# Moving the split of the next phase's first weight block behind a gate step on VectorE, in a two-layer decoder trunk

## The chip, the cores and the metric

The kernel runs on one core of one Trainium2 chip. The metric is device time in microseconds (us) of one execution, as the median of several runs.

## The reference

One inference step of a two-layer trunk: 1024 prompt tokens and 8 decode tokens, width 1024, all in float32. Layer 0 is a chunked gMLP mixer. Layer 1 is attention with a forget term, 16 heads of 64. The change lies in the first part of layer 1:

```python
p = xs @ kv_w + kv_b            # k, v of the prompt; logf = log_sigmoid(...)
p = h @ w_in + b_in             # q = p[..., :FA_WIDTH]; z = p[..., FA_WIDTH:]
logits = einsum('nqhd,nkhd->nhqk', q, k) * HEAD_DIM**-0.5
decay = c_q[..., :, None] - c_k[..., None, :]          # c = cumsum(logf)
p = softmax(where(causal, logits + decay, -inf))
o = einsum('nhqk,nkhd->nqhd', p, v)
f = (o * silu(z)) @ w_out + b_out
```

## The kernel before

**Precision.** Every large product is made of three matmuls (`three`, L1671 to L1673): each operand is split into a high part (a copy rounded to fp32r) and a low part (the operand less its high part), and low weights by high data, high weights by low data and high by high are added up in PSUM. For a weight block of 128x1024, ScalarE (ACT) makes `w_hi` and VectorE (DVE) makes `w_lo` by one subtraction (`lo`, L1027, or `lo_scaled`, L1032, called through `split_lo(j, q)`); each counts up the semaphore `lo_ready`. TensorE's (PE's) first matmul of a block has `w_lo` as its weights.

**Phases.** Layer 1 runs in eight phases j = 0 to 7, one for every pair of heads. Each needs four weight blocks q = 0 to 3 (k, q, v and z of the pair), each worked off by PE in 16 steps of three matmuls (`step(j, q, n)`, half = n // 8). The work is woven by hand: phase j on PE holds blocks 2 and 3 of its own pair, all its attention, and blocks 0 and 1 of pair j+1. In `phase` of the TensorE program `steps(a, b)` numbers the 64 steps of the phase: 0 to 15 are block 2, 16 to 31 block 3, and 32 to 47 are block 0 of the next pair. Step 32 waits for `lo_ready` of that block and for `z_evac(j, 0)`, which frees its PSUM bank. In the last phase PE makes no steps past 31.

**Attention.** First the largest logit of each query is found: PE writes `peak(j, 0)` to `peak(j, 7)` (L1970, L1971) and DVE reduces each (`peak`, L1401). `peak(j, 6)` on PE waits for the reduction of `peak(j, 5)`, not for `split_lo`. Then come 12 chunks c of 128 keys by up to 512 queries, two heads each. PE makes `scores(j, c)` (L1997, L1998), DVE adds the decay and mask (`exponents(j, c)`, L1443, with `mask_block`, L1425), ACT exponentiates (L925) and rounds (L927), GpSimd (POOL) subtracts (`p_low(j, c)`, L531) to get `p_lo`, and PE makes `values(j, c)` (L2016 to L2018). In between, DVE moves the z block out of PSUM (`z_evac`, L1338), and applies its tanh (`z_gate`, L1344).

**The order on PE around step 32** is, by hand:

```python
steps(29, 32); values(j, 0); scores(j, 2)
steps(32, 33); values(j, 1)
steps(33, 35); scores(j, 3)
steps(35, 37); values(j, 2)
```

Every engine works off its instructions in order, so whatever stands behind a waiting instruction waits too. `sample_rows` of block 0 at step 35 waits for `z_evac(j, 1)`; `scores(j, 3)` waits for `exponents(j, 1)`.

Of the kernel before, what the change touches and what calls it, by code (L numbers as in the profile page):

```python
# [61 lines left out]
def wait(eng, sem, value):  # L62

    if isinstance(value, int) and value <= 0:
        return
    eng.wait_ge(sem, value)


def settle(eng, sem):

    eng.sem_inc(sem, 1)


def trunk(nc, units, w_ada0, w_ada, c_t, x_t, cols_d, ws_t, bs_row, ln_rows, table, cache_k, cache_v, cache_f,
          y_out, ys_out, k_out, v_out, f_out, kqv_s_out, vn_out):
    ctx = ExitStack()
    with ctx:
        sems = {}

        def S(name):  # L80
            if name not in sems:
                sems[name] = ctx.enter_context(nc.semaphore(name))
            return sems[name]
# [194 lines left out]
        def chunk(c):  # L278

            half, kt = (0, c) if c < 4 else (1, c - 4)  # L280
            return half, kt, (kt - 4 * half) * P if kt >= 4 * half else 0, (c + half) % 2, kt >= 4 * half
# [733 lines left out]
        def _(dve):  # L1015
# [234 lines left out]
            def split_lo(j, q):  # L1250
                (lo_scaled if q in SCALED else lo)(U_B + 4 * j + q, (U_B + q) % 2)
# [61 lines left out]
            def take_samples(j, q):  # L1313

                dve.wait_ge(S("mm"), 12 * j + 3 * q + 1)
                settle(dve, S("settled"))
                v.tensor_copy(samp[:, :], bank(1)[:, 0:P]).then_inc(S("samp_ready"), 1)

            def evac_s(j, q):

                kind = KIND[q]
                dve.wait_ge(S("samp_fold"), 4 * j + q + 1)
                v.tensor_scalar(kqvzS[:, kind, j, :], bank(1)[:, P:P + 9], col_at("b_kqvz", kind * KB + j), None, ALU.add)\
                    .then_inc(S("ev_s"), 1)
                if q == 3:
                    dve.wait_ge(S("ev_s"), 4 * j + 4)
                    wait(dve, S("z_th2"), 2 * j)
                    v.tensor_scalar(hbz2[:, :], kqvzS[:, 3, j, 8:9], 0.5, None, ALU.mult).then_inc(S("hbz_ready"), 1)
# [11 lines left out]
            def z_gate(j, half):  # L1340

                cs = slice(half * HALF, half * HALF + HALF)
                dve.wait_ge(S("zs_done"), 4 * j + 2 * half + 1)
                v.scalar_tensor_tensor(y2T[:, j, cs], zth[:, half, :], 1.0, y2T[:, j, cs], ALU.add, ALU.mult)\  # L1344
                    .then_inc(S("zs_done"), 1)
# [8 lines left out]
            def kq_low(j, n):  # L1354

                tile, src = ((KA, kf), (QA, qf))[n]
                for h in range(2):
                    rows, other = slice(h * HD, (h + 1) * HD), slice((1 - h) * HD, (2 - h) * HD)
                    dve.wait_ge(S("kq_hi"), 4 * j + 2 * n + h + 1)
                    settle(dve, S("settled"))  # L1360
                    v.tensor_tensor(tile[other, h, :], src[rows, :], tile[rows, h, :].bitcast(F32), ALU.subtract)\
                        .then_inc(S("kq_lo"), 1)
# [42 lines left out]
            def peak_round(j, half):  # L1405
                dve.wait_ge(S("nl_ready"), 16 * j + 8 * half + 8)
                if half == 1:
                    dve.wait_ge(S("b_done"), 2 * j + 1)
                for h in range(2):
                    v.tensor_tensor(md[:, h, :].rearrange("p (t q) -> p t q", t=4), over(ident[:, :], 4),  # L1410
                                    wide(nmin[:, h, 4 * half:4 * half + 4], P), ALU.mult).then_inc(S("nr_ready"), 1)

            def key_decay(j):
                wait(dve, S("arg_ready"), 24 * j)
                src = ccol[:, 2 * j:2 * j + 2, :] if isinstance(j, int) else ccol[:, bass.ds(2 * j, 2), :]
                v.tensor_copy(cph[:, :, :], src).then_inc(S("cph_in"), 1)

            def mask_block(j, c):

                half, kt, off, slot, diag = chunk(c)  # L1420
                if kt == 0:
                    dve.wait_ge(S("mb_ready"), 2 * j + 1)
                else:
                    dve.wait_ge(S("arg_ready"), 24 * j + 2 * c)
                v.tensor_tensor(mb[:, :, off:off + P], mb[:, :, off:off + P], over(maskb[:, :], 2), ALU.add)\  # L1425
                    .then_inc(S("mb_masked"), 1)

            def exponents(j, c):
                half, kt, off, slot, diag = chunk(c)
                if c == 0:  # L1430
                    mask_block(j, 0)
                if diag:
                    dve.wait_ge(S("mb_masked"), 8 * j + kt + 1)
                for h in range(2):
                    r = (2 * c + h) % 4
                    dve.wait_ge(S("s_done"), 24 * j + 2 * c + h + 1)
                    wait(dve, S("pv_done"), 24 * j + 2 * c + h - 3)
                    if c in (0, 4) and h == 0:
                        dve.wait_ge(S("mb_ready"), 2 * j + half + 1)
                    if c == 0 and h == 0:  # L1440
                        dve.wait_ge(S("cph_in"), j + 1)
                    settle(dve, S("settled"))
                    v.scalar_tensor_tensor(parg[:, r, off:HALF], ps[1 + slot][:, h, off:HALF], cph[:, h, kt:kt + 1],  # L1443
                                           mb[:, h, off:HALF], ALU.add, ALU.add).then_inc(S("arg_ready"), 1)
                if c in (0, 1, 2, 7, 8, 9, 10):
                    mask_block(j, c + 1)

            def gate_o(j, half):

                cs = slice(half * HALF, half * HALF + HALF)  # L1450
                dve.wait_ge(S("pv_done"), 24 * j + 8 + 16 * half)
                dve.wait_ge(S("zs_done"), 4 * j + 4)
                settle(dve, S("settled"))
                v.tensor_tensor(y2T[0:HD, j, cs], bank(6)[0:HD, :], y2T[0:HD, j, cs], ALU.mult)
                v.tensor_tensor(y2T[HD:P, j, cs], bank(7)[HD:P, :], y2T[HD:P, j, cs], ALU.mult).then_inc(S("o_step"), 1)
# [24 lines left out]
            def phase(j, more):  # L1480
                later = not isinstance(j, int) or j > 0
                take_samples(j, 2)
                kq_low(j, 1)
                evac_s(j, 2)
                if later:
                    gate_o(j - 1, 1)
                key_decay(j)
                peak(j, 0)
                peak(j, 1)
                split_lo(j, 3)  # L1490
                peak(j, 2)
                peak(j, 3)
                peak_round(j, 0)
                if later:
                    invert(j - 1, 1, 0)
                peak(j, 4)
                peak(j, 5)
                take_samples(j, 3)
                split_lo(j + 1, 0)
                peak(j, 6)  # L1500
                evac_s(j, 3)
                v_lo(j)
                peak(j, 7)
                peak_round(j, 1)
                exponents(j, 0)
                z_evac(j, 0)
                exponents(j, 1)
                z_gate(j, 0)
                exponents(j, 2)
                z_evac(j, 1)  # L1510
                exponents(j, 3)
                if more:
                    take_samples(j + 1, 0)
                z_gate(j, 1)
                if later:
                    invert(j - 1, 1, 1)
                if more:
                    evac_s(j + 1, 0)
                else:
                    tok(1, qtok1, 0)  # L1520
                if later:
                    divide_o(j - 1, 1)
                exponents(j, 4)
                gate_o(j, 0)
                exponents(j, 5)
                invert(j, 0, 0)
                exponents(j, 6)
                if more:
                    split_lo(j + 1, 1)
                invert(j, 0, 1)  # L1530
                exponents(j, 7)
                divide_o(j, 0)
                if more:
                    take_samples(j + 1, 1)
                exponents(j, 8)
                if more:
                    evac_s(j + 1, 1)
                    split_lo(j + 1, 2)
                else:
                    score(0)  # L1540
                exponents(j, 9)
                if not more:
                    score(1)
                exponents(j, 10)
                if not more:
                    score(2)
                exponents(j, 11)
                if more:
                    kq_low(j + 1, 0)
# [722 lines left out]
```

## Time and profile before

| | |
|---|---|
| three runs | 1801.84, 1806.63, 1806.03 us, median 1806.03 |
| the profiled execution | 1801.84 us, its span 1800.4 us |
| PE busy | 1664.9 us, 92% |
| DVE busy | 1007.8 us, 56% |
| ACT busy | 624.2 us, 35% |
| POOL busy | 419.1 us, 23% |
| phases 0 to 7 | from 964 to about 1604 us of the span |

The span is the time from the first to the last instruction of the profiled execution; 1.4 us of its time lie outside it. A phase's start is taken here from the one instruction `cph<-ccol` (L1416) that DVE runs in each.

### The profile page before, as it was taken

Reading aid. Unit: us, or ns where it says so; the run is one execution under the profiler, and the core shown is the slowest. Engines: PE = TensorE matmul, PEld = TensorE weight load, DVE = VectorE, ACT = ScalarE, POOL = GpSimd, SP = SyncE. Lnnn points to the kernel's source line nnn. Section 1 sums busy time; section 2 is a strip of 40 time slices with the busy share of each in tenths; the row PEclk is TensorE's granted clock in tenths of the full one; section 3 lists DMA queues with packets and bytes.
Section 4 is the critical chain, followed back from the end, with each engine's and each line's share of the span. In section 5 each row is a group of like instructions: output and inputs, shape, how many; then the busy total and the mean of one; then the engine's idle time right before and its main releaser. Section 6 shows DMA issues by size and latency. Waiting matters only on the chain.

```text
span 1800.4 us, 27937 instructions
## 1 busy us (share of the span) xinstructions
PE 1664.9 (92%) x10096; PEld 1441.9 (80%) x10096; DVE 1007.8 (56%) x1567; ACT 624.2 (35%) x980; POOL 419.1 (23%) x432
## 2 busy tenths in 40 slices
PE   6999989999999989999669999999999999968975
PEld 4899989999999989999547878777777778746742
DVE  3433353343433345235626676867676776889875
ACT  2312221211212135234413646364554646361121
POOL 0000011011101100001310625243342525254221
PEclk8999999999999999999869999999999999979986
DMA  8111022221222212234213122211222121248767
GB/s 354 36 47 47 35 74 80 88 77 68 93 82 74 79 58 88 98 121 146 87 50 100 42 83 61 68 58 58 70 68 60 58 82 35 73 143 281 249 236 302
DMA packets 50191, 180.45 MB, mean 100 GB/s; under 512 B 6522, under 2 KB 8186, under 8 KB 48850
## 3 DMA queue, kind: packets, MB, share of 16 engines
q1 hardware_dynamic: 31650, 116.11, 19.0%
q0 software_dynamic: 18480, 63.53, 9.8%
q8 instruction: 38, 0.62, 0.1%
q14 instruction: 23, 0.19, 0.0%
HBM read 154.07 MB, written 17.15 MB: 95 GB/s over the span
## 4 chain that ended last, share of the span: by engine, by line
PE 75%; DVE 11%; issue 4%; ACT 3%; DMA 3%; POOL 2%; POOLq 0%; SPq 0%; DVEq 0%; ACTq 0%
PE bank L1671 20%; PE bank L1673 18%; PE bank L1672 18%; PE bank L2016 2%; PE bank L1970 2%; PE bank L2018 2%; PE bank L2017 2%; PE bank L1803 2%; DVE pages L1384 1%; PE bank L1998 1%; PE bank L1997 1%; DMA fsw<-units 1%; POOL p_lo L531 1%; DVE bank L1401 1%; DVE scol L1387 1%
## 5 line engine op out<-in xcount | busy, mean ns | idle before, releaser
L1671 PE MATMUL bank<-h_hi,w_lo 128*128 128x344 f32 x1152 | 374.6, 325 | 9.9 <-DVE h_lo L1069 8.7
L1672 PE MATMUL bank<-h_lo,w_hi 128*128 128x344 f32 x1152 | 368.9, 320 | 0.0
L1673 PE MATMUL bank<-h_hi,w_hi 128*128 128x344 f32 x1152 | 368.7, 320 | 0.0
L531 POOL TENSOR_TENSOR p_lo<-parg,p_hi 128x512 fp32r<-128x512 f32 (+1 forms) x192 | 214.1, 1132 | 168.2 <-ACT p_hi L927 167.7
L1671 PE MATMUL bank<-x_hi,w_lo 128*128 128x512 f32 x528 | 223.1, 422 | 8.5 <-POOL x_lo L485 6.7
L1671 PEld LDWEIGHTS bank<-h_hi,w_lo 128*128 128x128 f32 x1152 | 217.6, 189 | 14.9 <-issue 12.3
L1672 PEld LDWEIGHTS bank<-h_lo,w_hi 128*128 128x128 f32 x1152 | 217.8, 189 | 0.2 <-issue 0.2
L1673 PEld LDWEIGHTS bank<-h_hi,w_hi 128*128 128x128 f32 x1152 | 217.6, 189 | 0.0
L1672 PE MATMUL bank<-x_lo,w_hi 128*128 128x512 f32 x528 | 210.9, 400 | 0.0
L1673 PE MATMUL bank<-x_hi,w_hi 128*128 128x512 f32 x528 | 210.8, 399 | 0.0
L1671 PE MATMUL bank<-y_hi,w_lo 128*128 128x320 f32 (+2 forms) x512 | 179.3, 350 | 26.1 <-DVE w_lo L1027 14.5
L1027 DVE TENSOR_TENSOR w_lo<-raw,w_hi 128x1024 fp32r<-128x1024 f32 x105 | 144.4, 1375 | 73.7 <-ACT w_hi L671 72.4
L1672 PE MATMUL bank<-y_lo,w_hi 128*128 128x320 f32 (+2 forms) x512 | 176.1, 344 | 0.0
L1673 PE MATMUL bank<-y_hi,w_hi 128*128 128x320 f32 (+2 forms) x512 | 176.0, 344 | 0.0
L467 POOL TENSOR_TENSOR vcur<-V,vr 128x1024 f32<-128x1024 f32 x16 | 31.1, 1944 | 521.7 <-PE bank L1803 318.0
L1443 DVE SCALAR_TENSOR_TENSOR parg<-bank,cph,mb 128x512 f32<-128x512 f32 (+1 forms) x192 | 109.0, 609 | 64.3 <-PE bank L1998 60.9
L925 ACT ACTIVATE parg<-parg 128x512 f32<-128x512 f32 (+1 forms) x192 | 98.9, 515 | 118.3 <-DVE parg L1443 118.1
L671 ACT ACTIVATE w_hi<-raw 128x1024 fp32r<-128x1024 f32 x105 | 111.1, 1058 | 57.7 <-PE bank L1673 51.1
L1671 PEld LDWEIGHTS bank<-y_hi,w_lo 128*128 128x128 f32 x512 | 98.8, 193 | 36.3 <-issue 18.0
L1671 PEld LDWEIGHTS bank<-x_hi,w_lo 128*128 128x128 f32 x528 | 101.9, 193 | 31.8 <-issue 7.6
L1673 PEld LDWEIGHTS bank<-x_hi,w_hi 128*128 128x128 f32 x528 | 101.0, 191 | 24.2
L1672 PEld LDWEIGHTS bank<-x_lo,w_hi 128*128 128x128 f32 x528 | 101.8, 193 | 15.6
(297 smaller groups left out, 2649.5 us busy)
## 6 DMA issues: line engine op xcount, KB each, us to landing
raw<-units SPq DMA_DIRECT2D x121, 512.0 KB, 3.3
ada_ring<-w_ada SPq DMA_DIRECT2D x32, 512.0 KB, 3.2
pages<-cache_k POOLq DMA_DIRECT2D x32, 512.0 KB, 5.1
pages<-cache_v POOLq DMA_DIRECT2D x32, 512.0 KB, 7.5
ada_first<-w_ada SPq DMA_DIRECT2D x8, 1024.0 KB, 15.0
ckb<-scr_c POOLq DMA_DIRECT2D x16, 512.0 KB, 4.4
KX<-KA SPq DMA_DIRECT2D x32, 256.0 KB, 4.3
xT<-x_t SPq DMA_DIRECT2D x2, 2064.0 KB, 23.3
```

Of the source, the lines that this page charges most:

```text
L531: g.tensor_tensor(p_lo[:, r, off:HALF], parg[:, r, off:HALF], p_hi[:, r, off:HALF].bitcast(F32), ALU.subtract).then_inc(S("p_ready"), 1)
L671: A(w_hi[:, slot, :, :], raw[:, slot, :, :], ACT.Copy).then_inc(S("hi_ready"), 1)
L925: A(parg[:, r, off:HALF], parg[:, r, off:HALF], ACT.Exp, scale=SCALE).then_inc(S("p_exp"), 1)
L1027: v.tensor_tensor(w_lo[:, slot, :, :], raw[:, slot, :, :], w_hi[:, slot, :, :].bitcast(F32), ALU.subtract)\
L1443: v.scalar_tensor_tensor(parg[:, r, off:HALF], ps[1 + slot][:, h, off:HALF], cph[:, h, kt:kt + 1], mb[:, h, off:HALF], ALU.add, ALU.add).t ...
L1671: mm(out, lhs_lo, rhs_hi, start=first, stop=False)
L1672: mm(out, lhs_hi, rhs_lo, start=False, stop=False)
L1673: return mm(out, lhs_hi, rhs_hi, start=False, stop=last)
L1803: last = mm(pair(3)[:, t * P:(t + 1) * P], vcur[:, t, :], rhs, start=True, stop=True)
L1970: mm(out[:, ks], QA[:, h, qs], KA[:, h, ks], start=True, stop=ks.stop < (qt + 1) * P)
L2016: mm(out, v_block(0, kt, h), p_hi[:, r, off:HALF], start=kt == 0, stop=False)
L2017: mm(out, v_block(0, kt, h), p_lo[:, r, off:HALF], start=False, stop=False)
```

## The change

On DVE, `split_lo(j + 1, 0)`, which makes `w_lo` of block 0 of the next pair, is moved from its place between `take_samples(j, 3)` and the reduction of `peak(j, 6)` to a place behind `z_gate(j, 0)` and ahead of `exponents(j, 2)`. It is in the program of every phase. No other engine's program is changed, and no instruction is added or removed.

```diff
@@ -1496,7 +1496,6 @@
                 peak(j, 4)
                 peak(j, 5)
                 take_samples(j, 3)
-                split_lo(j + 1, 0)
                 peak(j, 6)
                 evac_s(j, 3)
                 v_lo(j)
@@ -1506,6 +1505,7 @@
                 z_evac(j, 0)
                 exponents(j, 1)
                 z_gate(j, 0)
+                split_lo(j + 1, 0)
                 exponents(j, 2)
                 z_evac(j, 1)
                 exponents(j, 3)
```

## Rows read from the trace of the kernel before

**Rows 1.** The page: its head and PE's busy time.

```profile
span 1800.4 us, 27937 instructions
...
PE 1664.9 (92%) x10096; PEld 1441.9 (80%) x10096; DVE 1007.8 (56%) x1567; ACT 624.2 (35%) x980; POOL 419.1 (23%) x432
```

**Rows 2.** Busy us by stage: PE, PEld, DVE, ACT, POOL; then clock, DMA share, GB/s.

```profile
1126.30:1207.90 81.60, 80.64 (x439) 62.91 (x437) 59.31 (x102) 42.52 (x71) 32.85 (x31) 1.00 0.20 64
```

**Rows 3.** What PE waited for in phases 1 to 6: total us, times, longest.

```profile
PE bank L2016 <- POOL p_lo L531: 3.5, 12, 0.3
```

**Rows 4.** Timeline of DVE at the old place: start, duration, instruction, idle before.

```profile
1141.05 1.21 DVE L1027 TENSOR_TENSOR w_lo<-raw,w_hi 128x1024 fp32r<-128x1024 f32 x1
1143.79 1.10 DVE L1401 CUSTOM_DVE_ANT_0 bank<-bank,ckb 128x896 f32<-128x896 f32 x1 [1.52 <-PE bank L1971]
```

**Rows 5.** Timeline of PE, the end of the first half of `peak(2, 6)`.

```profile
1143.37 0.23 PE L1971 MATMUL bank<-identb,maskb 128*128 128x128 bf16 x1
```

**Rows 6.** Timeline of DVE around the new place, in phase 2.

```profile
1155.79 1.55 DVE L1425 TENSOR_TENSOR mb<-mb,maskb 128x256 f32<-128x256 f32 x1
1157.26 1.50 DVE L1344 SCALAR_TENSOR_TENSOR y2T<-zth,y2T 128x512 f32 x1
1158.69 0.86 DVE L1443 SCALAR_TENSOR_TENSOR parg<-bank,cph,mb 128x256 f32<-128x256 f32 x2
...
1162.22 0.61 DVE L1443 SCALAR_TENSOR_TENSOR parg<-bank,cph,mb 128x128 f32<-128x128 f32 x2 [1.55 <-PE bank L1998]
...
1163.20 0.68 DVE L1344 SCALAR_TENSOR_TENSOR y2T<-zth,y2T 128x512 f32 x1
```

**Rows 7.** Timeline of POOL there: its third to sixth subtraction of the phase.

```profile
1157.02 1.19 POOL L531 TENSOR_TENSOR p_lo<-parg,p_hi 128x384 fp32r<-128x384 f32 x1
1158.18 1.47 POOL L531 TENSOR_TENSOR p_lo<-parg,p_hi 128x384 fp32r<-128x384 f32 x1
...
1160.32 1.50 POOL L531 TENSOR_TENSOR p_lo<-parg,p_hi 128x256 fp32r<-128x256 f32 x2 [0.68 <-ACT p_hi L927]
```

**Rows 8.** Timeline of PE there; the row at 1158.39 begins step 32.

```profile
1155.87 0.50 PE L2016 MATMUL bank<-p_hi,Vst 128*128 128x512 f32 x1 [0.30 <-POOL p_lo L531]
...
1158.26 0.29 PE L1998 MATMUL bank<-QA,KX 128*128 128x256 f32 x1
1158.39 0.40 PE L1671 MATMUL bank<-x_hi,w_lo 128*128 128x512 f32 x1
...
1164.25 0.28 PE L2016 MATMUL bank<-p_hi,Vst 128*128 128x256 f32 x1
```

**Rows 9.** Timeline of PE's weight loads, second head of `values(2, 1)`.

```profile
1159.69 0.19 PEld L2016 LDWEIGHTS bank<-p_hi,Vst 128*128 128x128 f32 x1 [0.24 <-POOL p_lo L531]
```

**Rows 10.** Timeline of DVE in layer 0's output product: a weight split.

```profile
701.97 1.23 DVE L1027 TENSOR_TENSOR w_lo<-raw,w_hi 128x1024 fp32r<-128x1024 f32 x1 [2.26 <-ACT w_hi L671]
```

**Rows 11.** Timeline of PE: four stalls and the matmuls behind them.

```profile
703.34 0.38 PE L1671 MATMUL bank<-y_hi,w_lo 128*128 128x320 f32 x1 [2.19 <-DVE w_lo L1027]
...
873.55 1.83 PE L1827 MATMUL bank<-ident,rT 128*128 128x128 f32 x8 [2.68 <-DVE rT L1280]
...
1578.34 0.80 PE L2016 MATMUL bank<-p_hi,Vst 128*128 128x512 f32 x1 [2.57 <-ACT rc L891]
...
1579.36 0.63 PE L2018 MATMUL bank<-p_hi,Vst 128*128 128x512 f32 x1
...
1600.64 0.53 PE L2016 MATMUL bank<-p_hi,Vst 128*128 128x256 f32 x1 [1.21 <-POOL p_lo L531]
```

**Rows 12.** Busy us and granted clock by stage, around two of these stalls.

```profile
699.70:703.10 3.40, 1.45 (x10) 1.19 (x9) 1.14 (x2) 2.22 (x4) 0.00 (x0) 1.00 0.65 231
873.80:877.20 3.40, 3.40 (x13) 2.99 (x12) 1.65 (x4) 0.00 (x0) 0.00 (x0) 0.52 0.02 5
```

**Rows 13.** The chain that ended last, in order of time, in phase 7.

```profile
1565.97 0.48 DVE parg L1443
...
1569.15 0.39 PE bank L2016
```

## The prediction, made before the changed kernel was run

> **What bounds the kernel now.** I began with the page: PE is busy for 92% of the span, DVE for 56% [rows 1]. An average over stages says little about one instruction, so I next cut the attention phases out by stage. Phase 2 takes 81.60 us, of which PE is busy for 80.64 and DVE for 59.31, at a granted clock of 1.00 [rows 2]. PE has about 1 us of slack in a phase, and every microsecond that it is kept waiting beyond that lengthens the phase. The list of waits says what the slack is: over six phases PE waited 3.5 us for `p_lo`, twice a phase, and little for anything else [rows 3]. So VectorE work costs nothing as long as PE never waits for it. The question is not how much DVE does but where PE stands when the moved subtraction ends. For that I read the timelines of DVE, POOL and PE side by side in phase 2, at the old place and at the new.
>
> **The old place: nothing is gained.** The split runs there from 1141.05 for 1.21 us. Behind it DVE sits idle for 1.52 us and starts the reduction of `peak(2, 6)` at 1143.79, released by PE [rows 4], whose matmul for the first head began at 1143.37 and lasted 0.23 us, to 1143.60 [rows 5]. PE's peak does not wait for the split, so without it DVE is idle for 2.7 us in place of 1.5 and starts the reduction at the same time. The cover is PE's own work; were it gone, the gain would be at most 1.21 us a phase.
>
> **The new place: DVE.** `z_gate(2, 0)` ends at 1157.26 + 1.50 = 1158.76, and `exponents(2, 2)` now begins at 1158.69 [rows 6]. The split takes that slot. Its least price is 1.21 us [rows 4], so that it ends at 1159.90. But the gate took 1.50 us here and 0.68 us at 1163.20 [rows 6]. Counted back from its end, 0.68 us begin at 1158.08, which is 0.13 us before POOL's third subtraction ends (1157.02 + 1.19 = 1158.21) [rows 7]. I read this as VectorE waiting for GpSimd. The fourth subtraction follows, and its 1.47 us for the same shape as the third's 1.19 [rows 7] say that it in turn waited for the gate. The two take turns: after `mb` (1155.79, ends 1157.34), although the gate was next on DVE at once, POOL's subtraction came between them. By that pattern the split waits for the fourth subtraction, which ends at 1158.18 + 1.47 = 1159.65, really begins at 1159.52, and ends at 1160.73: 2.04 us by the clock. I keep 1.21 as the lower bound and take 2.04, since the nearest rows, the two instructions ahead of it, both show the turn-taking.
>
> The Trainium skill (SBUF — State Buffer, "SBUF: two separate sides") has it that VectorE operations with two SBUF inputs and GpSimd share one pair of ports under an exclusive lock that is held for the whole instruction. The gate's 1.50 us beside 0.68 agree with that. By this rule the split takes about 2.0 us, without it 1.2, and the sum would be smaller by some 6 to 7 us.
>
> **The new place: PE.** Step 32 begins at 1158.39, straight behind `scores(2, 2)` at 1158.26 [rows 8], and its first weights are the very `w_lo` that is now unfinished. All PE work behind it waits, attention and projection alike. From the end of such a split to the first matmul I take 0.14 us: in layer 0 one ended at 701.97 + 1.23 = 703.20 [rows 10] and PE went on at 703.34 [rows 11]. That gives 1160.87, which is 2.48 us late; the first matmul behind a stall also takes 0.50 in place of 0.40 us [rows 8], so 2.58. One wait goes away in exchange: the second head of `values(2, 1)` waits 0.24 us for `p_lo` now [rows 9], and with PE late that is hidden. Net 2.34 us a phase, in phases 0 to 6: 7 x 2.34 = 16.4 us.
>
> **What is late next.** `exponents(2, 2)` moves by 2.0 us, and with it POOL's next two subtractions, which end at 1160.32 + 1.50 = 1161.82 now [rows 7] and at 1163.9 then; `values(2, 2)` needs them at 1164.25 [rows 8], itself 2.3 us later. That is covered. Before `exponents(2, 3)` DVE was idle for 1.55 us, waiting for PE [rows 6], so `z_evac(2, 1)` and all that follows on DVE are late by PE's stall and no more. I find nothing further to add, and nothing that gives the stall back, since PE has no other idle time in the phase.
>
> **The last phase** has no step 32, but the chain that ended last passes from PE into DVE exactly at `exponents(7, 2)`, 1565.97, and over ACT and POOL to PE at 1569.15 [rows 13]. The split stands in front of it there too, with the same 1.21 to 2.04 us; I take 2.0.
>
> **PE's clock.** The stall leaves PE idle from 1158.55 to 1160.87, 2.3 us. What such a stall does to the granted clock has to be bounded from both sides. After 2.19 us (703.34) nothing happened, and the clock was 1.00 [rows 11, 12]. After 2.57 us (1578.34) and even after 1.21 us (1600.64) matmuls ran at the half level: 0.63 us in place of 0.40 for 128x512, 0.53 in place of 0.28 for 128x256 [rows 8, 11]. After 2.68 us (873.55) the clock stood at 0.52 for 3.4 us [rows 11, 12]. So 2.3 us lie between. The work around 703.34 is solid; ahead of 1578.34 and 1600.64 PE was already thinned by waits and small matmuls. Here PE has waited 0.3 us for `p_lo` shortly before [rows 8] and then comes to the narrow scores, so it is nearer to the second kind. I expect the clock to fall to 1.2 GHz in five of the seven phases (bounds: none and all). A fall of 3.4 us costs between 3.4 x (1 - 0.40/0.63) = 1.2 us and half of it, 1.7; I take 1.45, so 5 x 1.45 = 7.3 us (0 to 11.9).
>
> **Sum.** 16.4 + 2.0 + 7.3 = 25.7 us. The profiled execution took 1801.84 us and would take 1827.5. It was the fastest of three; the median was 1806.03, 4.2 us above it, and for a median I forecast 1806.0 + 25.7 = 1831.7, about 1832 us. The measurement can tell 0.3% (5.4 us) from no change.
>
> **The rivals.**
>
> *The clock holds.* Everything as above, but no fall: 1806.0 + 18.4 = 1824.4 us. For it speaks 703.34; against it 1578.34, a stall only a little longer. The Trainium skill (TensorE: Matmul & The Clock Gate, "Why this matters for your kernels") warns only of longer idle gaps between bursts, which read strictly makes this rival the forecast; the falls behind 1.21 and 2.57 us do not agree with it. Chance 0.22.
>
> *No turn-taking.* VectorE holds on and the split ends at 1159.90. PE goes on at 1160.04, 1.75 us late with the first matmul, less 0.24: 7 x 1.51 + 1.2 = 11.8 us, 1817.8 us, the clock falling seldom if at all. Against it stands the gate directly ahead. Chance 0.14.
>
> *PE's slack takes it in.* This needs the split to end by 1158.39 or so. Even with the gate at 0.68 us it would start near 1157.9 and end near 1159.1, so 0.3% would be kept only if the timeline of DVE shifted as a whole. 1806 us, chance 0.04.
>
> *Faster:* the old place was on the path. If DVE were late for `peak(j, 6)`, removing 1.21 us there would shorten seven phases by up to 8.5 us, and with a hidden new place give 1797.5 us. It decides when DVE's idle time behind the split is nil; it is 1.52 us. Chance 0.02.
>
> **How the numbers follow.** The main case has 0.52, the clock holding 0.22, no turn-taking 0.14, hidden 0.04, faster 0.02, and 0.06 are left for more than forecast (two stalls in a phase, or falls that last longer). The range runs from the third case, 1817, to all seven phases with a fall of 1.7 us and the 0.24 us not given back: 16.4 + 2.0 + 11.9 + 1.7 = 32.0, 1838. Slower by over 0.3%: 0.94, within 0.3%: 0.04, faster: 0.02.
>
> **What the changed profile would show.** DVE idle for about 2.7 us ahead of `peak(j, 6)`; `w_lo` directly behind the gate, lasting near 2.0 us where 1.2 would be the third case; a new wait of PE's L1671 for DVE's `w_lo`, seven times, near 2.3 us; phases of 84 to 85.5 us; in most of them a stretch of 128x512 matmuls of 0.63 us behind step 32. No such wait, or phases of 81.6 us, would prove me wrong; so would a clock of 1.00 throughout, in its part.

## The result, and the profile after

The changed kernel takes 1834.97 us (median of four, 1833.53 to 1838.61) against 1806.33 us for the kernel before, measured beside it: a ratio of 1.0167, with an interval of 1.0143 to 1.0190. That is 28.6 us slower; 25.7 were forecast. Here and below the ratio is an estimate over all runs of both kernels, so it differs a little from the quotient of the two medians (1.0159 here); the interval is the one that counts.

The page's head, where [rows 1] stood before:

```profile
span 1832.5 us, 27943 instructions
...
PE 1677.3 (92%) x10096; PEld 1450.2 (79%) x10096; DVE 1016.2 (55%) x1567; ACT 624.4 (34%) x980; POOL 418.2 (23%) x432
```

The shares say nothing: PE is 92% busy before and after, although PE waiting is the whole loss. Part of the added busy time is even the loss itself, matmuls that took longer. The phases show it. This is busy time by stage of the changed kernel, one row for each of phases 0 to 6, with the columns of [rows 2], where a phase took 81.60 us:

```profile
962.30:1046.35 84.05, 81.39 (x448) 64.11 (x448) 56.47 (x100) 43.70 (x72) 32.98 (x31) 1.00 0.19 63
1046.35:1131.90 85.55, 82.26 (x438) 64.33 (x437) 60.12 (x102) 42.50 (x71) 32.89 (x31) 0.98 0.19 62
1131.90:1217.44 85.54, 82.27 (x438) 64.38 (x437) 60.10 (x101) 42.53 (x71) 32.88 (x31) 0.98 0.19 61
...
1473.69:1558.79 85.10, 81.91 (x438) 64.21 (x437) 60.08 (x101) 42.52 (x71) 32.84 (x31) 0.98 0.14 49
```

Phase 0 kept a clock of 1.00 and grew by 2.3 us (it took 81.73 before). Phases 1 to 6 all stand at 0.98 and grew by 3.8 us on average (the three that are left out look like their neighbours, 85.38 to 85.48 us at 0.98). The seven together take 596.5 us, before 571.2: 25.3 us of the loss lie here.

PE's waits from phase 1 to 6 (total us, times, longest), where [rows 3] had those for `p_lo` and little else:

```profile
PE bank L1671 <- DVE w_lo L1027: 13.3, 6, 2.2
PE bank L2016 <- POOL p_lo L531: 3.9, 12, 0.4
```

One new wait of 2.2 us a phase, for exactly the moved subtraction. The waits for `p_lo` grew by 0.4 us in all, so nothing else came to be late by much. At the old place, DVE's timeline in phase 2 (against [rows 4]) has the idle time grown and nothing gained:

```profile
1148.19 1.10 DVE L1401 CUSTOM_DVE_ANT_0 bank<-bank,ckb 128x896 f32<-128x896 f32 x1 [2.65 <-PE bank L1971]
```

At the new place, the same timeline (against [rows 6]):

```profile
1161.77 1.50 DVE L1344 SCALAR_TENSOR_TENSOR y2T<-zth,y2T 128x512 f32 x1
1163.19 2.01 DVE L1027 TENSOR_TENSOR w_lo<-raw,w_hi 128x1024 fp32r<-128x1024 f32 x1
1165.13 0.86 DVE L1443 SCALAR_TENSOR_TENSOR parg<-bank,cph,mb 128x256 f32<-128x256 f32 x2
```

And POOL's third and fourth subtraction, in one row (against [rows 7]):

```profile
1161.52 2.60 POOL L531 TENSOR_TENSOR p_lo<-parg,p_hi 128x384 fp32r<-128x384 f32 x2
```

They end at 1164.12, and the split ends 1.08 us later, at 1165.20. From the end of POOL's fourth subtraction to the end of the split the forecast had the same 1.08 us (1159.65 to 1160.73).

And PE's timeline there (against [rows 8]), with the clock of that stretch behind it:

```profile
1162.77 0.28 PE L1998 MATMUL bank<-QA,KX 128*128 128x256 f32 x1
1165.26 0.78 PE L1671 MATMUL bank<-x_hi,w_lo 128*128 128x512 f32 x1 [2.21 <-DVE w_lo L1027]
1165.83 0.63 PE L1672 MATMUL bank<-x_lo,w_hi 128*128 128x512 f32 x1
...
1168.28 0.53 PE L2018 MATMUL bank<-p_hi,Vst 128*128 128x384 f32 x1
...
1168.90 0.39 PE L1672 MATMUL bank<-x_lo,w_hi 128*128 128x512 f32 x1
```

```profile
1165.50:1168.80 3.30, 3.30 (x10) 3.02 (x11) 1.58 (x4) 1.56 (x4) 2.02 (x3) 0.51 0.00 0
```

The subtraction lasts 2.01 us and PE starts 0.06 us after it. What comes next is easily overlooked: the matmuls of 128x512 take 0.63 us in place of 0.40, and it is some 3.5 us before they take 0.39 again. PE is called busy in all of this stretch, at half its clock.

Phase 0 is different in one thing that the average hides. Its stall is the longest of all, and the matmuls behind it keep full speed:

```profile
996.06 0.47 PE L1671 MATMUL bank<-x_hi,w_lo 128*128 128x512 f32 x1 [2.31 <-DVE w_lo L1027]
```

So the length of the stall alone does not decide whether the clock falls. Ahead of it PE had waited for `p_lo` once, for 0.22 us; in phase 2 it had waited twice. Whether that is what decides was not tested.

```profile
1160.37 0.50 PE L2016 MATMUL bank<-p_hi,Vst 128*128 128x512 f32 x1 [0.41 <-POOL p_lo L531]
...
1161.61 0.50 PE L2016 MATMUL bank<-p_hi,Vst 128*128 128x512 f32 x1 [0.28 <-POOL p_lo L531]
```

The rest of the loss lies from phase 7 on. In the profiled executions, the time from its start to the end of the span is 273.7 us after and 265.1 us before, 8.6 us more. By the medians only 28.6 - 25.3 = 3.3 us are left for it. The profiled executions are not good for this part: in e1 below, where phase 7 is as before but for the narrow subtraction, the same stretch takes 269.5 us, so it varies by some 4 us without any change.

### The profile page after: what moved, and what is told of

It is laid out like the page before. It is cut to its first block, busy times and chain, and to the rows that moved or that the text cites. A ratio compares the mean times of both kernels' runs of the same rounds, so it can differ in the third digit from the quotient of the medians.

```text
span 1832.5 us, 27943 instructions
## 1 busy us (share of the span) xinstructions
PE 1677.3 (92%) x10096; PEld 1450.2 (79%) x10096; DVE 1016.2 (55%) x1567; ACT 624.4 (34%) x980; POOL 418.2 (23%) x432
## 4 chain that ended last, share of the span: by engine, by line
PE 74%; DVE 11%; issue 5%; ACT 3%; POOL 3%; DMA 3%; POOLq 1%; SPq 0%; DVEq 0%; ACTq 0%
PE bank L1671 19%; PE bank L1672 18%; PE bank L1673 18%; PE bank L2016 2%; PE bank L2017 2%; PE bank L2018 2%; PE bank L1803 2%; PE bank L1970 2%; DVE w_lo L1027 2%; POOL p_lo L531 1%; PE bank L1998 1%; PE bank L1997 1%; DMA fsw<-units 1%; DVE bank L1401 1%; PE bank L1783 1%
## 5 line engine op out<-in xcount | busy, mean ns | idle before, releaser
L1671 PE MATMUL bank<-x_hi,w_lo 128*128 128x512 f32 x528 | 224.9, 426 | 23.7 <-DVE w_lo L1027 15.6
L1027 DVE TENSOR_TENSOR w_lo<-raw,w_hi 128x1024 fp32r<-128x1024 f32 x105 | 151.7, 1445 | 70.0 <-ACT w_hi L671 68.5
L1671 PEld LDWEIGHTS bank<-y_hi,w_lo 128*128 128x128 f32 x512 | 98.8, 193 | 36.3 <-issue 16.1
L1401 DVE CUSTOM_DVE_ANT_0 bank<-bank,ckb 128x256 f32<-128x256 f32 (+7 forms) x128 | 94.2, 784 | 38.5 <-PE bank L1971 37.3
```

What stands on the lines that cost most here:

```text
L1027: v.tensor_tensor(w_lo[:, slot, :, :], raw[:, slot, :, :], w_hi[:, slot, :, :].bitcast(F32), ALU.subtract)\
L1401: v.tensor_tensor_reduce(out=out, in0=out, in1=ckb[:, h, 0:(qt + 1) * P], scale=-1.0, scalar=3e38, op0=ALU.add, op1=ALU.min, accum_out=nmi ...
L1671: mm(out, lhs_lo, rhs_hi, start=first, stop=False)
```

## The experiments

"The kernel before" is always run beside the experiment on the same chip; ratios are to it.

**e1: is the old place really free?** From the kernel before, on DVE at the old place (`...` marks lines that are not shown):

```diff
-                split_lo(j + 1, 0)
+                split_none(j + 1, 0)
...
+            def split_none(j, q):
...
+                v.tensor_tensor(w_lo[:, slot, 0:1, 0:8], raw[:, slot, 0:1, 0:8], w_hi[:, slot, 0:1, 0:8].bitcast(F32), ALU.subtract)\
+                    .then_inc(S("lo_ready"), 1)
```

> The kernel before, with the subtraction of block 0 at its old place cut to 8 columns in all eight phases, so most of the low part of that block's weights is left out; the semaphore is still counted. My theory: the old place was covered by PE's work, so phases stay at 81.6 us and the time at that of the kernel before (within 0.1%). Rival (the old place was on the path): up to 8 x 1.2 = 9.6 us faster, phases of 80.4 us.

Measured: 1805.62 us, ratio 1.0007 (0.9989 to 1.0024). Phase 2:

```profile
1130.56:1212.14 81.58, 80.62 (x438) 62.90 (x437) 58.22 (x101) 42.53 (x71) 32.85 (x31) 1.00 0.20 64
```

DVE is 1.1 us less busy than in [rows 2] and the phase lasts as long. Work of 1.2 us, eight times, was free there. On the path it would have been 9.6 us, and the interval leaves a gain of 2.0 at most. So no new place for this subtraction could have gained anything by leaving the old one.

**e2: is it the clock?** From the changed kernel, in `step` of PE:

```diff
                     wait(pe, *((S("zs_done"), 4 * j - 3) if q == 0 else ...))
+                    if q == 0 and not (isinstance(j, int) and j == 0):
+                        for _ in range(9):
+                            mm(bank(0), ones[:, :], x_hi[:, 0, 0:HALF], start=True, stop=True)
                     pe.wait_ge(S("lo_ready"), U_B + 4 * j + q + 1)
```

> The changed kernel, with nine matmuls of 128x512 that compute nothing put in front of PE's wait for w_lo in step 32 of phases 0 to 6 (9 x 0.23 = 2.1 us of work in a stall of 2.3 us). My theory: the stall stays as long but PE is not idle in it, so the granted clock stays at 1.00 and phases last about 84.0 us in place of 85.4; about 8 to 9 us faster than the changed kernel. Rival (the phases are 85.4 us for another reason, such as POOL or DVE being late behind the split): phases stay at 85.4 us, the time that of the changed kernel.

Measured: 1825.23 us, ratio 1.0118 (1.0095 to 1.0142), 9.7 us faster than the changed kernel's median. The two were not run beside each other; in the profiled executions the seven phases take 587.7 us in place of 596.5, 8.8 us less. Its phase 2, and PE's timeline in it:

```profile
1133.23:1217.20 83.97, 82.80 (x447) 64.55 (x446) 60.13 (x101) 42.52 (x71) 32.86 (x31) 1.00 0.20 62
```

```profile
1164.18 2.25 PE L1930 MATMUL bank<-x_hi,ones 128*128 128x512 f32 x9
1166.60 0.50 PE L1671 MATMUL bank<-x_hi,w_lo 128*128 128x512 f32 x1 [0.17 <-DVE w_lo L1027]
1166.93 0.39 PE L1672 MATMUL bank<-x_lo,w_hi 128*128 128x512 f32 x1
```

Step 32 is as late as ever (33.4 us behind the start of the phase in both), but the matmuls behind it run at full clock. Useless work on PE took 1.4 to 1.6 us off each of six phases. This parts the loss of a phase cleanly: 84.0 - 81.6 = 2.4 us for the wait, 85.5 - 84.0 = 1.5 us for the clock.

**e3: is POOL what makes the subtraction slow?** From the changed kernel:

```diff
-                split_lo(j + 1, 0)
                 exponents(j, 2)
+                split_lo(j + 1, 0)
```

> The split moved one step further, behind exponents(j, 2), where POOL has just ended its fourth subtraction and not begun the next. My theory (DVE and POOL take turns): the split lasts 1.2 us in place of 2.0, but ends at about 1161.1 on the scale of the kernel before, 0.4 us later than in the changed kernel, so PE waits 0.4 us longer: phases of about 85.8 us and 1 to 3 us slower than the changed kernel in all, since phase 7 loses less. Rival (the split itself takes 2.0 us in this stretch, whatever POOL does): it lasts 2.0 us, ends 1.2 us later, phases of 86.6 us, 8 us slower than the changed kernel.

Measured: 1840.39 us, ratio 1.0202 (1.0180 to 1.0225). DVE's timeline in phase 2, then POOL's:

```profile
1168.70 0.86 DVE L1443 SCALAR_TENSOR_TENSOR parg<-bank,cph,mb 128x256 f32<-128x256 f32 x2
1169.59 0.42 DVE L1425 TENSOR_TENSOR mb<-mb,maskb 128x256 f32<-128x256 f32 x1
1169.94 1.22 DVE L1027 TENSOR_TENSOR w_lo<-raw,w_hi 128x1024 fp32r<-128x1024 f32 x1
```

```profile
1164.53 5.10 POOL L531 TENSOR_TENSOR p_lo<-parg,p_hi 128x512 fp32r<-128x512 f32 x4 [3.31 <-ACT p_hi L927]
1170.33 2.10 POOL L531 TENSOR_TENSOR p_lo<-parg,p_hi 128x256 fp32r<-128x256 f32 x2 [0.69 <-ACT p_hi L927]
```

Between POOL's subtractions the split lasts 1.22 us, and now it is POOL that pays: the two of 128x256 take 2.10 us in place of 1.50 [rows 7]. So 0.8 of the 2.0 us are a wait of DVE for POOL. My number for the whole run was too low: 5.4 us slower than the changed kernel (5.3 in the seven phases), not 1 to 3. PE's wait for `w_lo` was 2.7 us long, and in two of the phases the matmuls at half clock went on for 5.9 us in place of 3.1 to 3.6 (phase 2: 87.11 us at 0.96), which I had not reckoned with.

**e4: is it PE's wait, or DVE's lateness?** From the changed kernel, in `phase` of PE:

```diff
-                steps(32, 33)
                 values(j, 1)
-                steps(33, 35)
+                steps(32, 35)
```

> The changed kernel, with values(j, 1) ahead of step 32 on PE, so that PE has 1 us of attention work to do while the split runs. My theory: the delay behind step 32 shrinks from 2.3 to about 1.4 us and comes in two pieces, so the clock falls in none or few phases: phases of 83.0 us, about 1820 us in all. Rival (what costs is DVE's delay of exponents(j, 2), not PE's wait for w_lo): phases stay at 85.4 us.

Measured: 1821.08 us, ratio 1.0084 (1.0055 to 1.0113), phases of 82.7 to 83.0 us at a clock of 1.00, where DVE's lateness alone would have left 85.4. DVE's order is that of the changed kernel and `exponents(j, 2)` is as late, so what a phase loses follows from where PE waits. PE's waits for `w_lo` are now 1.7 us in six phases. Those for `p_lo` are 7.6 us in place of 3.9, since `values(j, 1)`, drawn forward, meets POOL's fourth subtraction unfinished:

```profile
1163.48 0.44 PE L2016 MATMUL bank<-p_hi,Vst 128*128 128x384 f32 x1 [0.59 <-POOL p_lo L531]
```

**e7: one step earlier.** From the changed kernel:

```diff
+                split_lo(j + 1, 0)
                 z_gate(j, 0)
-                split_lo(j + 1, 0)
```

> The split one step earlier than in the changed kernel: between exponents(j, 1) and z_gate(j, 0). My theory: by turn-taking it waits for POOL's third subtraction, lasts about 2.0 us here too, and ends 1.4 us earlier than in the changed kernel (1159.3 on the scale of the kernel before), so PE's delay is 1.15 us less the 0.24 us given back, 0.9 us: phases of 82.5 us, no fall of the clock, about 1814 us. Rival (a stall of any length behind step 32 lets the clock fall): phases of 84.0 us, about 1824 us.

Measured: 1816.55 us, ratio 1.0069 (1.0046 to 1.0092), the split 2.03 us long. Phase 2:

```profile
1132.26:1214.85 82.59, 80.76 (x438) 63.01 (x437) 60.65 (x101) 42.53 (x71) 33.59 (x31) 1.00 0.20 63
```

The phase came out within 0.1 us, and a stall of 0.8 us did not move the clock. The total is 2.5 us above the expectation. The seven phases together make 6.8 of the 12.8 us by which e7 is slower than the kernel beside it (1803.80 us); the other 6 us lie outside them, and e7 does not say where.

**e5 and e6: phase 7 by itself.** e5 is the changed kernel with phase 7 as before, e6 the kernel before with phase 7 as changed:

```diff
                 take_samples(j, 3)
+                if more:                 # e6; "if not more" in e5
+                    split_lo(j + 1, 0)
                 peak(j, 6)
...
+                if not more:             # e6; "if more" in e5
+                    split_lo(j + 1, 0)
                 exponents(j, 2)
```

> The changed kernel with the split of phase 7 back at its old place; phases 0 to 6 as changed. My theory: phase 7 pays for the split on its own account, because exponents(7, 2) is on the chain that ended last there; 2 us from the 2.0 us of the split, and up to 1.5 us more from a fall of the clock behind it. So 2 to 3.5 us faster than the changed kernel, some 1831.5 to 1833 us. Rival (what is lost behind phase 6 is only carried over from the phases before): the time of the changed kernel.

> The kernel before with the split of phase 7 alone moved to the new place; phases 0 to 6 as before. My theory: 2 to 3.5 us (0.1 to 0.2%) slower than the kernel before, phases 0 to 6 of 81.6 us. Rival: no difference.

Measured: e5 1832.64 us, ratio 1.0157 (1.0124 to 1.0190), which doesn't tell it from the changed kernel by time. e6 1810.68 us, ratio 1.0039 (1.0022 to 1.0056): phase 7 alone costs some 7 us, 4.0 to 10.1 by the interval, twice and more what I expected. That is more than the 3.3 us that the medians of the changed kernel left; its interval leaves 0.5 to 9.0 us, so the two agree, but neither is sharp. PE's timeline of e6 in phase 7, with POOL's row behind it, shows a part of why (L2019 and L2026 are the lines L2016 and L2023 of the kernel before, moved by three):

```profile
1571.66 0.58 PE L2019 MATMUL bank<-p_hi,Vst 128*128 128x256 f32 x1 [2.18 <-POOL p_lo L531]
...
1573.93 3.58 PE L2026 MATMUL bank<-ident,kqvzS 128*8 128x128 f32 x16
```

```profile
1570.88 2.06 POOL L531 TENSOR_TENSOR p_lo<-parg,p_hi 128x256 fp32r<-128x256 f32 x2 [2.64 <-ACT p_hi L927]
```

`exponents(7, 2)` is 1.9 us late, PE waits 2.18 us for what follows from it, and the clock falls here too. POOL's two subtractions for `values(7, 2)` take 2.06 us in place of 1.49, as a gate of DVE now falls between them. The sixteen matmuls of the turn into rows (`turn`) took 1.9 us before and 3.6 now, and DVE's copy of their result (`qtok`) comes 40.9 us after the phase's start against 36.3. The changed kernel has the same: its turn takes 3.33 us and its `qtok` comes at 40.4 us, and in e5, with the split back in its place, at 36.3 again.

```profile
1595.86 3.33 PE L2023 MATMUL bank<-ident,kqvzS 128*8 128x128 f32 x16
```

**e9b: the clock in phase 7.** The same in e6, ahead of `values(7, 2)`:

```diff
+                if not more:
+                    pe.wait_ge(S("zs_done"), 4 * j + 1)
+                    for _ in range(8):
+                        mm(bank(0), ones[:, :], QA[:, 0, 0:HALF], start=True, stop=True)
                 values(j, 2)
```

> The kernel before with the split of phase 7 alone moved to the new place, and eight matmuls that compute nothing (8 x 0.23 = 1.9 us) in front of values(7, 2) on PE, where it is idle for 2.2 us. Theory from the runs so far: of the 4.4 us that the moved split costs in phase 7, 2.0 us are the split and the rest is the clock, which falls behind the stall and stretches the sixteen matmuls of the turn (L2023) from 1.9 to 3.6 us. So the turn lasts 1.9 us again, qtok comes about 38.4 us behind the start of the phase (36.3 in the kernel before, 40.9 with the split moved) and the run is about 2.4 us faster than with the split moved alone. Rival (the turn is long for another reason, such as the DMAs that start there): 3.6 us and no gain.

Measured: 1806.83 us, ratio 1.0007 (0.9994 to 1.0019). PE's timeline:

```profile
1566.74 2.08 PE L2080 MATMUL bank<-QA,ones 128*128 128x512 f32 x8
1569.10 0.39 PE L2019 MATMUL bank<-p_hi,Vst 128*128 128x256 f32 x1 [0.28 <-POOL p_lo L531]
...
1570.96 1.91 PE L2026 MATMUL bank<-ident,kqvzS 128*8 128x128 f32 x16
```

The turn takes 1.91 us again and `qtok` comes at 38.8 us. So of 4.6 us at that point 2.5 are the split (1.9 its own delay, 0.6 that of POOL) and 2.1 the clock. The filler gives back 3.9 us of the median, 5.4 when each run is taken against the kernel before beside it (6.9 and 1.5 us); 2.4 were expected. What it gives back beyond the 2.1 us is not explained.

**e8: using the old place's idle time for something better.** From the kernel before:

```diff
                 split_lo(j + 1, 0)
+                mask_block(j, 0)
                 peak(j, 6)
...
             def exponents(j, c):
-                if c == 0:
-                    mask_block(j, 0)
```

> The kernel before with mask_block(j, 0) moved from ahead of exponents(j, 0) into DVE's idle time behind split_lo(j + 1, 0), at the old place of the split. My theory: DVE's idle time there (1.5 us) covers it as it covered the split, exponents(j, 0) start 0.4 to 0.8 us earlier, and the two waits of PE for p_lo in values(j, 0), 0.58 us a phase together, go away: phases of 81.0 us, about 4 us (0.2%) faster than the kernel before. Rival (PE's waits for p_lo only move on to another chunk): phases stay at 81.6 us.

Measured: 1798.56 us, ratio 0.9971 (0.9953 to 0.9990), faster than both kernels. Phase 2, and all that PE waits for in phases 1 to 6:

```profile
1124.03:1204.75 80.72, 80.36 (x438) 62.96 (x437) 59.27 (x101) 42.51 (x71) 32.89 (x31) 1.00 0.21 65
```

```profile
PE bank L1969 <- ACT mb L916: 1.3, 6, 0.2
```

The waits for `p_lo` of [rows 3] are gone, and PE is busy for all but 0.4 us of the phase. The gain is somewhat above the expectation: phases of 80.7 us in place of 81.0, as PE's busy time fell by 0.3 us too (80.36 against 80.64), and 5.2 us by the medians in place of 4.

## Why the prediction was right, and where it was not

**Nothing gained at the old place:** shown twice, by 2.65 us of idle time there in the changed kernel (2.7 forecast) and by e1.

**The split takes 2.0 us because DVE and POOL take turns:** 2.01 us, forecast 2.04. e3 (1.22 us between POOL's instructions) and e7 (2.03 us behind the third) show that it is POOL. The rival without turn-taking, 1817.8 us, falls. The Trainium skill's exclusive lock (SBUF — State Buffer, "SBUF: two separate sides") agrees with these three lengths, and with POOL's 2.10 in place of 1.50 us in e3.

**PE's delay of 2.34 us in phases 0 to 6:** phase 0, at full clock, grew by 2.32, and e2's phases by 2.4. In all seven phases e2 lost 16.6 us, forecast 16.4. That it is so close is in part that small errors offset each other: PE starts 0.06 us behind the split and not 0.14, and the wait for `p_lo` ahead of `values(2, 0)`, which I took as unchanged, grew from 0.30 to 0.41 us. e4 shows that the wait of PE, not DVE's lateness, carries the loss. That what is late next on DVE and POOL was covered is shown by the list of PE's waits, with nothing new in it but `w_lo`.

**The clock:** 1.45 us a fall, measured 1.4 to 1.6 (e2). I counted five falls in the seven phases; there were six. The step was uncertain, its bounds were none and all, and the rows of stalls of 1.2 to 2.7 us could not decide it; that five came so near to six is luck in part. That PE's waits shortly before make the difference, as I argued, agrees with phase 0, where the stall was the longest and the clock held (in e3 too, behind 2.75 us), but no run tests it. The rival in which the clock holds is wrong for the changed kernel, and its seven phases are what e2 measured once PE was given something to do (16.6 us for 16.4). That its 1824.4 us also lie next to e2's 1825.2 is chance: the kernel before took 1803.15 us beside e2. The Trainium skill's advice (TensorE: Matmul & The Clock Gate, "Why this matters for your kernels"), taken strictly, would have left the clock alone in a stall this short; the 2.21 us of the changed kernel and the stretch at 0.51 behind them do not agree.

**The last phase is the term that was mis-sized.** I put it at 2.0 us, the length of the split. At `qtok` it is 4.1 us in the changed kernel and 4.6 in e6, and 7 us in the time of e6 (4.0 to 10.1 by its interval). I had found that the chain that ended last passes through `exponents(7, 2)` and did not carry the forecast of the clock over to it, though the stall of PE behind it, 2.18 us, is as long as in the other phases; that is 2.1 us (e9b). Nor did I see that POOL's next subtractions would take 0.6 us more. What lies behind `qtok` is open. The first product of the decode scores (`pages<-pages,qb`) takes 1.23 us in the profiled executions of the kernel before and of e9b, and 3.7 to 4.1 us in all the others, e1, e5 and e8 with phase 7 as before among them. So it comes without the move too, and the profiles of those two kernels look better by some 2.5 us than they should in such a comparison. The profiled execution of the kernel before was the shortest of its four, which is why the spans differ by 32.1 us and the medians by 28.6.

**The sum.** Phases 0 to 6 were put at 23.7 us and lost 25.3, the sixth fall being the difference; from phase 7 on 2.0 were forecast, and the medians leave 3.3.

## What to carry to other kernels

Before moving work off an engine's busy-looking place, look at what it waits for right behind that place: idle time that another engine ends means the work there was free, and e8 shows that it can take more. Weigh a new wait of PE twice, once for its length and once for the clock behind it, 1.5 us on top of 2.4 here, and in every place where it arises; the wait of 0.8 us in e7 cost no clock. A VectorE subtraction with both operands in SBUF beside GpSimd's also cost what was left of the GpSimd instruction here, 0.8 us. That does not hold for every instruction: `exponents(2, 2)`, which reads PSUM, lasts 0.86 us beside POOL's fourth subtraction [rows 6, 7] and 0.86 with POOL idle, in the changed kernel.

## What the runs showed of the hardware that was not expected

- Idle PE time costs more than idle: nine useless matmuls in each stall made the seven phases 8.8 us faster (e2), eight in phase 7 brought `qtok` forward by 2.1 us (e9b).
- The stretches of matmuls at half clock were alike, 3.1 to 3.6 us each, once in each of phases 1 to 6, whereas in e3, with a stall of about 2.7 us, two of these six had one of 5.9 us. Phase 0 had none in either kernel, though its stall was the longest in both, 2.31 us and 2.75 us.
- Taking turns is not certain. In phase 7 of the changed kernel the product of DVE, 1.23 us in the kernel before, seems to have waited for two subtractions of POOL in a row: it ends 1.08 us behind them, as the split does behind POOL's fourth. DVE's timeline, then POOL's:

```profile
1619.10 3.71 DVE L1384 TENSOR_TENSOR pages<-pages,qb 128x1024 f32<-128x1024 f32 x1 [0.69 <-DMA qb<-scr_q]
```

```profile
1619.21 2.52 POOL L531 TENSOR_TENSOR p_lo<-parg,p_hi 128x512 fp32r<-128x512 f32 x2
```
